# Cached index keys: five gather buffers, transposed keys in other areas, own scores ahead of the last gate steps, eight gate steps ahead of the stage

**Profiler page.** One profiled execution on the slowest core, in us unless ns is written; L12 is line 12 of the kernel. 1 busy time (PEld: TensorE's weight loads), 2 busy tenths in 40 slices (PEclk: granted clock), 3 DMA queues, 4 the chain that ended last, 5 costly groups with the idle time before them and its releaser, 6 DMA issues.

```text
span 2011.3 us, 37098 instructions
## 1 busy us (share of the span) xinstructions
PE 1825.3 (91%) x15484; PEld 1543.9 (77%) x15484; DVE 897.0 (45%) x1725; ACT 602.3 (30%) x1014; POOL 227.0 (11%) x290
## 2 busy tenths in 40 slices
PE   3999989979999999789977999999989769999996
PEld 2888866877888888677666888888877458888885
DVE  4422235213467788765312344444443555542224
ACT  6212235221223223134346322222222242322232
POOL 7500003750000000020310000000002200000000
PEclk8999989988999999899989999999999889999998
DMA  6333330432333333322331122222235425453343
GB/s 209 95 106 86 101 107 28 128 108 58 100 104 84 104 96 92 84 70 58 87 86 43 48 55 55 58 72 58 58 82 146 141 75 158 139 155 107 92 122 144
DMA packets 306629, 190.98 MB, mean 95 GB/s; under 512 B 12639, under 2 KB 293472, under 8 KB 304802
## 3 DMA queue, kind: packets, MB, share of 16 engines
q1 hardware_dynamic: 267046, 153.72, 27.9%
q10 hardware_dynamic: 33588, 23.14, 3.6%
q0 software_dynamic: 5888, 12.60, 2.1%
HBM read 170.59 MB, written 19.03 MB: 94 GB/s over the span
## 4 chain that ended last, share of the span: by engine, by line
PE 75%; DVE 10%; ACT 5%; POOL 4%; issue 3%; SPq 1%; DMA 1%; ACTq 0%; DVEq 0%; POOLq 0%
PE pj L544 59%; POOL UB L452 4%; PE mb L832 2%; PE mb L825 2%; DVE wsp L1287 2%; ACT wsp L980 1%; PE pj L782 1%; DVE idx L1372 1%; PE mb L841 1%; DVE hT L1310 1%; PE pj L717 1%; PE mb L699 1%; PE mb L895 1%; SPq L318 1%; PE mb L883 1%
## 5 line engine op out<-in xcount | busy, mean ns | idle before, releaser
L544 PE MATMUL pj<-hT,wsp 128*128 128x260 f16 x8832 | 1067.3, 276 | 8.7 <-ACT kIT L1003 3.1
L544 PEld LDWEIGHTS pj<-hT,wsp 128*128 128x128 f16 x8832 | 864.9, 99 | 164.1 <-issue 27.8
L1287 DVE SCALAR_TENSOR_TENSOR wsp<-raw,wsp 128x2048 f16<-128x2048 f32 x124 | 284.1, 2291 | 296.4 <-ACT wsp L980 294.0
L544 PE MATMUL pj<-UB,wsp 128*128 128x260 f16 x2304 | 266.3, 275 | 9.0 <-DVE UB L1744 5.8
L980 ACT ACTIVATE wsp<-raw 128x2048 f16<-128x2048 f32 x124 | 236.1, 1904 | 122.5 <-DMA raw<-in_w_pb_dram 89.7
L544 PEld LDWEIGHTS pj<-UB,wsp 128*128 128x128 f16 x2304 | 224.0, 97 | 46.6 <-DVE UB L1744 7.3
L452 POOL DMA_INDIRECT UB<-in_cache_kidx_dram,off_i x128 | 141.9, 1109 | 289.0 <-PE mb L626 230.2
L544 PE MATMUL pj<-UA,wsp 128*128 128x260 f16 x768 | 93.0, 279 | 4.2 <-DVE idx L1774 4.2
L544 PEld LDWEIGHTS pj<-UA,wsp 128*128 128x128 f16 x768 | 76.0, 99 | 18.8 <-issue 5.3
L1003 ACT ACTIVATE UA<-pj 128x520 f32 (+1 forms) x28 | 16.8, 601 | 220.1 <-PE pj L544 181.5
L1676 DVE COPY UA<-mb 128x512 f32<-128x512 f32 x48 | 33.2, 692 | 102.7 <-PE mb L832 102.7
(11 more groups left out here) (394 smaller groups left out, 1766.6 us busy)
## 6 DMA issues: line engine op xcount, KB each, us to landing
raw<-in_w_in_dram SPq DMA_DIRECT2D x92, 1024.0 KB, 5.6
raw<-in_w_o_dram SPq DMA_DIRECT2D x16, 1024.0 KB, 6.1
idx<-in_state_ssm_dram ACTq DMA_DIRECT2D x32, 256.0 KB, 2.9
raw<-in_w_pa_dram SPq DMA_DIRECT2D x16, 512.0 KB, 4.7
raw<-in_w_pb_dram SPq DMA_DIRECT2D x16, 512.0 KB, 5.8
gates<-kIT ACTq DMA_DIRECT2D x16, 260.0 KB, 2.0
idx<-gates SPq DMA_DIRECT2D x16, 260.0 KB, 2.9
UA<-in_x_prompt_dram SPq DMA_DIRECT2D x4, 1024.0 KB, 10.7
```

Source lines behind the costliest of these rows:

```text
L544: m = te.matmul(pj[pair][:, half, 0:HALF], wsp[:, slot, ws, k0 + k, :], rhs[:, k, xs, half * HALF:half * HALF + HALF], start=(k == 0 and w ...
L1287: ve.scalar_tensor_tensor(out=wsp[:, slot, 1, :, :].rearrange("p k n -> p (k n)"), in0=raw[:, slot, :, :].rearrange("p k n -> p (k n)"), s ...
```

**Timings so far.**

| what | us |
|---|---|
| median of 3 runs | 2014.22 (2008.2 to 2018.63) |
| the profiled execution: its time, its span | 2013.09, 2011.3 |
| TensorE matmul busy | 1825.3 (91%) |
| VectorE, ScalarE, GpSimd busy | 897.0, 602.3, 227.0 |
| chain that ended last: TensorE; GpSimd's key gathers (L452) | 75%; 4.1% of the span |

**Task.**

```python
def indexer_scores(q_idx, w_idx, k_idx):
    s = jnp.einsum('bthd,bld->bthl', q_idx.astype(jnp.float32), k_idx.astype(jnp.float32)) * IDX_DIM ** -0.5
    return jnp.einsum('bthl,bth->btl', jax.nn.relu(s), w_idx.astype(jnp.float32)) * IDX_HEADS ** -0.5

def dsa_sample(...):
    kidx_past = cache_kidx[layer, page_table].reshape(B, PAST_LEN, IDX_DIM).astype(k_idx.dtype)
    kidx_all = jnp.concatenate([kidx_past, k_idx], axis=1)
    ...
    scores = jnp.where(causal[None], indexer_scores(q_idx, w_idx, kidx_all), -jnp.inf)
    _, sel = lax.top_k(scores, n_sel)
    ...
# mixer_layer: the merge gates gA, gB are further columns of the same projection h @ w_in
    merged = jax.nn.sigmoid(ga) * y_a + jax.nn.sigmoid(gb) * y_b
```

**Patch.** Five gather buffers in place of three; the transposed keys go to eight pieces of 512 columns in other areas, one of which holds the relus of the prompt's scores, so ScalarE now waits for the prompt's sums. Eight of the 128 gate steps move ahead of the stage: six between the transposes and small matmuls before the prompt's scores, two behind the prompt's scores. The own scores stand behind the last sample's scores, ahead of the last eight gate steps, in another PSUM bank, and VectorE's last `lo` of the stage moves behind the first count.

```diff
-        kraw = [... for x in (4608, 6656, 2 * T)]
-        kTp = [UBf[:, 8704 + 2048 * i:10752 + 2048 * i]... for i in range(2)]
+        kraw = [... for x in (4608, 6656, 2 * T, 8704, 10752)]
+        kTq = [[UBf[:, x:x + 512] for x in row] for row in ((12800, 13312, 13824, 14336), (14848, 15360, 15872, 3584))]
...
-                if b >= 3:
-                    pool.wait_ge(kp_ps, 4 * (b - 2))
+                if b >= 5:
+                    pool.wait_ge(kp_ps, 4 * (b - 4))
                 for c in range(16):
-                    g.indirect_dma_start(out=kraw[b % 3][:, c, :], ...).then_inc(kraw_in[b % 3], 16)
+                    g.indirect_dma_start(out=kraw[b % 5][:, c, :], ...).then_inc(kraw_in[b % 5], 16)
...
                 m.then_inc(kv_ps, 1)
+                if t:
+                    gate_part(1)
             te.matmul(mb[2][:, 0:64], swap[:, :], ...).then_inc(q_swap, 1)
+            gate_part(1)
             pe.wait_ge(w_x, 1)
             te.matmul(mb[3][:, 0:P], ones[0:NS, :], ...).then_inc(q_swap, 1)
+            gate_part(1)
...
+            gate_part(2)
             pe.wait_ge(idx_relu, 48)
...
             kidx_T(0)
             for b in range(NS):
                 if b + 1 < NS:
                     kidx_T(b + 1)
                 kidx_score(b)
-                gate_part(8 if b + 1 < NS else 16)
-            pe.wait_ge(proj_evac, G_C)
-            for b in range(NS):
-                m = te.matmul(pj[1][:, 0, 16 * b:16 * b + 16], ...)
-            m.then_inc(ks_ps, 1)
+                if b == NS - 1:
+                    pe.wait_ge(ks_sum, NS - 1)
+                    for r in range(NS):
+                        m = te.matmul(pj[0][:, 0, 16 * r:16 * r + 16], ...)
+                    m.then_inc(ks_ps, 1)
+                gate_part(8)
             pe.wait_ge(ks_sum, NS + 1)
...
             act.wait_ge(kv_out, 32 * 5 + 16 * 5)
+            act.wait_ge(idx_acc, 48)
...
-                    lo(b % 2, G_H + b + 3)
+                    if b < NS - 1:
+                        lo(b % 2, G_H + b + 3)
...
             ve.tensor_reduce(part, ge3, AX, ALU.add).then_inc(cnt_part, 1)
+            lo(1, G_H + 10)
             dve.wait_ge(cnt_all, 1)
```

More of the change, by code:

```diff
@@ L146, in build @@
         wa16 = UBf[:, 15872 - 1536:15872].bitcast(F16).rearrange("p (s k n) -> p s k n", s=2, k=KT)
-        kraw = [UBf[:, x:x + 2048].rearrange("p (c d) -> p c d", c=16) for x in (4608, 6656, 2 * T)]
-        kTp = [UBf[:, 8704 + 2048 * i:10752 + 2048 * i].rearrange("p (c d) -> p c d", c=16) for i in range(2)]
+        kraw = [UBf[:, x:x + 2048].rearrange("p (c d) -> p c d", c=16) for x in (4608, 6656, 2 * T, 8704, 10752)]
+        kTq = [[UBf[:, x:x + 512] for x in row] for row in ((12800, 13312, 13824, 14336), (14848, 15360, 15872, 3584))]
         rel = UBf[:, 12800:14848].rearrange("p (r n) -> p r n", r=4)
@@ L240, in build @@
         idx_ps, idx_relu, idx_acc, idx_mask = sem("idx_ps"), sem("idx_relu"), sem("idx_acc"), sem("idx_mask")
-        off_done, kraw_in = sem("off_done"), [sem(f"kraw_in{i}") for i in range(3)]
+        off_done, kraw_in = sem("off_done"), [sem(f"kraw_in{i}") for i in range(5)]
         kp_ps, kp_sb, ks_ps, ks_sum = sem("kp_ps"), sem("kp_sb"), sem("ks_ps"), sem("ks_sum")
@@ L448, in _ @@
                     pool.wait_ge(parT_ps, 22)
-                if b >= 3:
-                    pool.wait_ge(kp_ps, 4 * (b - 2))
+                if b >= 5:
+                    pool.wait_ge(kp_ps, 4 * (b - 4))
                 for c in range(16):
-                    g.indirect_dma_start(out=kraw[b % 3][:, c, :], out_offset=None, in_=kidx_rows,
+                    g.indirect_dma_start(out=kraw[b % 5][:, c, :], out_offset=None, in_=kidx_rows,
                                          in_offset=bass.IndirectOffsetOnAxis(ap=off_i[:, 16 * b + c:16 * b + c + 1].bitcast(U32), axis=0),
-                                         ).then_inc(kraw_in[b % 3], 16)
+                                         ).then_inc(kraw_in[b % 5], 16)
             for t in range(1, TT):
@@ L616, in _ @@
                           kIT[lo:lo + 64, 0:P * (t + 1)], start=True, stop=True).then_inc(idx_ps, 1)
+            gate_part(2)
             pe.wait_ge(idx_relu, 48)
             def kidx_T(b):
-                pe.wait_ge(kraw_in[b % 3], 256 * (b // 3 + 1))
+                pe.wait_ge(kraw_in[b % 5], 256 * (b // 5 + 1))
                 for q in range(4):
@@ L625, in kidx_T @@
                     for u in range(4):
-                        m = te.transpose(mb[q][:, u * P:u * P + P], kraw[b % 3][:, 4 * q + u, :], ident[:, :])
+                        m = te.transpose(mb[q][:, u * P:u * P + P], kraw[b % 5][:, 4 * q + u, :], ident[:, :])
                     m.then_inc(kp_ps, 1)
@@ L635, in kidx_score @@
                 for c in range(16):
-                    m = te.matmul(pj[0][:, b % 2, 32 * c:32 * c + 32], kTp[b % 2][:, c, :], qblk[:, b, :],
+                    m = te.matmul(pj[0][:, b % 2, 32 * c:32 * c + 32], kTq[b % 2][c // 4][:, (c % 4) * P:(c % 4) * P + P], qblk[:, b, :],
                                   start=True, stop=True)
@@ L643, in _ @@
                 kidx_score(b)
-                gate_part(8 if b + 1 < NS else 16)
-            pe.wait_ge(proj_evac, G_C)
-            for b in range(NS):
-                m = te.matmul(pj[1][:, 0, 16 * b:16 * b + 16], kIT[0:64, NP + b:NP + b + 1].broadcast_to([64, P]),
-                              qblk[0:64, b, 0:16], start=True, stop=True)
-            m.then_inc(ks_ps, 1)
+                if b == NS - 1:
+                    pe.wait_ge(ks_sum, NS - 1)
+                    for r in range(NS):
+                        m = te.matmul(pj[0][:, 0, 16 * r:16 * r + 16], kIT[0:64, NP + r:NP + r + 1].broadcast_to([64, P]),
+                                      qblk[0:64, r, 0:16], start=True, stop=True)
+                    m.then_inc(ks_ps, 1)
+                gate_part(8)
             pe.wait_ge(ks_sum, NS + 1)
@@ L1060, in _ @@
                     act.wait_ge(kp_ps, 4 * b + q + 1)
-                    sc.activation(kTp[b % 2][:, 4 * q:4 * q + 4, :].rearrange("p a b -> p (a b)"), mb[q][:, :],
+                    sc.activation(kTq[b % 2][q], mb[q][:, :],
                                   ACT.Copy).then_inc(kp_sb, 1)
@@ L1383, in _ @@
                     dve.wait_ge(ks_sum, b + 1)
-                    lo(b % 2, G_H + b + 3)
+                    if b < NS - 1:
+                        lo(b % 2, G_H + b + 3)
                 else:
                     link(ve.scalar_tensor_tensor(out=wsum[:, 0:P].rearrange("p (b h) -> p b h", h=IH),
-                                                 in0=pj[1][:, 0, 0:P].rearrange("p (b h) -> p b h", h=IH), scalar=0.0,
+                                                 in0=pj[0][:, 0, 0:P].rearrange("p (b h) -> p b h", h=IH), scalar=0.0,
                                                  in1=wbc[:, :, :], op0=ALU.max, op1=ALU.mult))
```

**Predicted.** TensorE, and behind it GpSimd issuing gathers, were taken to bound the stage of cached keys. Terms 10.6 + 1.4 + 5.5 + 5.3 = 22.8 us, plus another microsecond or two, gave 1990 us, range 1981 to 1999.

**Outcome.** Faster: a run takes 1.1% less time than it did.

| what | before | after |
|---|---|---|
| median, us | 2014.03 (2008.19 to 2018.63, 6 runs) | 1993.26 (1988.48 to 1994.55, 6 runs) |
| ratio, 95% interval | | 0.9893 [0.9879, 0.9906] |
| the profiled execution: time, span | 2013.09, 2011.3 | 1988.48, 1986.7 |
| TensorE matmul busy | 1825.3 (91%) | 1821.5 (92%) |
| chain that ended last: TensorE, GpSimd | 75%, 4% | 80%, 0% |

The kernel became 20.8 us faster by the medians, 21.5 us by the ratio; 1990 us within 1981 to 1999 had been forecast. The two profiled executions lie 24.6 us apart, since that of after is the fastest of its six.

A forecast was written before the change was run, and what follows sets the result against it.

The forecast's parts named there:

- The gathers: Stage of cached index keys: five buffers let samples 3 and 4 be gathered early, ending TensorE's waits of 10.6 us.
- slow restart: Behind the long wait for gathered keys: 12 matmuls ran in 2.81 us against 1.4 us, giving another 1.4 us.
- The steps ahead: Eight gate steps leave the stage, taking out 5.5 us, and fall where TensorE waits for ScalarE or VectorE.
- another microsecond or two: Evacuation of a gate tile now hides behind scores, worth this much beyond the sum of 22.8 us.
- The tail: End of the stage: with own scores ahead, the 7.3 us gap shrinks by about 5, entered as 5.3 us.
- The other side: First tiles: 32 early gathers, 43 us of issuing, collide with weight loads and starve TensorE; then about 2017 us.

**Why the prediction was right, and which of its terms were not.**

**The main cause.** TensorE sets the time of the stage of the cached keys and of the tiles behind it, and the change took waits and work away from TensorE there. In the traces of the two kernels the stretch from the first transpose of cached keys to the second count of the search behind the stage shrank from 169.85 to 145.22 us, by 24.6 us: 15.5 us of waits (10.6 us for gathered keys, 4.9 us in the chain of evacuation, remainder, own sums and count at the end, 1.5 us at tile boundaries, against 1.5 us of new waiting for the prompt's sums), 5.2 us of gate steps that now run ahead, and 3.9 us of rows at the lower clock. The traced execution of the changed kernel, 1988.48 us, is the fastest of its six, so these parts sum to more than the 20.8 us between the medians. Undone one at a time, the three parts cost 6.6 us (gathers held back, 1999.87 us), 8.9 us (steps back in the stage, 2002.11 us) and 4.7 us (own scores and remainder in their old places, 1997.96 us) against 1993.26 us: each is a gain of its own, and 20.2 us together match the 20.8 us of the whole. How exactly they add up is not shown: a second set of four executions of the changed kernel, on another chip, had a median of 1988.93 us, and against that each part costs 4.3 us more. And that the total came out near the forecast (22.8 us and a microsecond or two) is partly luck, since two terms missed in opposite directions: the gathers gave 3 to 5 us less than forecast, the steps ahead about 3 us more.

**The gathers.** The forecast said that early gathers of two samples would end the waits of 10.6 us and a slow restart of 1.4 us behind them, 12 us together. The mechanism is right: with the change the last gather went out at 389.5 us (394 had been worked out), the last sample was wanted at 428.5 us (425), and no wait for gathered keys was left. The size is the term that failed: holding the gathers back again cost 6.6 us by the medians and 8.5 us by the ratios, and the five buffers alone gave the old kernel about 9 us (2005.73 us, ratio 0.9955 [0.9940, 0.9969]). With the gathers held back, waits of 7.0 us returned and not 10.6, since TensorE, having waited 4.85 us for the sample before, came later to the last one. The wait had been read from one execution. It is only the slack between two paces, that of GpSimd (1.35 us a gather) and that of TensorE, and in a second trace of the old kernel it was 4.43 us: TensorE came to the last sample at the same time, having lost in slow rows what it had lost in the first wait before, and the data came 4.4 us sooner. The forecast also left out the new wait of 1.5 us, which follows from laying transposed keys over the relus: ScalarE's copy started at 327.00 us, right behind the last of the prompt's sums on VectorE. It shows in full only where the first transposes ran at full clock; with the five buffers alone they ran slowly and no such wait is seen.

**The steps ahead.** The eight gate steps set ahead were forecast at 5.5 us, the price of eight steps, with their new places free. The places are free: from ScalarE's weight conversion in front of the first copy of the layer's own keys to the first transpose of cached keys both traces show 45.05 us (280.45 to 325.50, 279.19 to 324.24), and TensorE's waits on the way fell from 10.1 to 6.4 us. But taking the steps back cost 8.9 us by the medians, and 12.2 us of the stretch in the traces. Beside 5.4 us of work, two things came back. Tile boundaries stood in front of key transposes again, where six waits of 0.35 to 0.41 us show. And the first sixteen transposes took 3.18 us in place of 1.97, at a granted clock of 0.59 in place of 1.00 (all four traces with the steps ahead show 1.97 us; of four without them, three are slow and one is not); that cost next to nothing, as the wait behind them for the copy of the keys fell from 1.54 to 0.33 us. The rest, 4.4 us in this one trace, was slow rows elsewhere, and that the steps ahead prevent those is not shown. The forecast's "another microsecond or two" for evacuation behind scores is the tile boundaries: 1.5 us of waits in the kernel before, none after.

**The tail.** Breaking up the gap of 7.3 us behind the last gate step was forecast at 5.3 us; putting own scores and remainder back cost 4.7 to 6 us. That the size came out is in part luck. The own scores were counted at 2 us and took 3.27 us, with 48 slow matmuls behind (7.46 us, not 5.53); on the other hand the first tile behind the old gap ran slowly, 12.63 us in the chain and not 10.75, and that went with the gap. And the forecast had the own scores in the chain, but in the kernel before VectorE's own sums (L1386) follow the weight conversion on ScalarE (L980) and the remainder on VectorE (L1287), and the own scores, 476.19 to 478.15 us, run beside these. The timeline of before (start us, us, what, count, wait):

```profile
476.03 1.90 ACT L980 ACTIVATE wsp<-raw 128x2048 f16<-128x2048 f32 x1
478.04 2.29 DVE L1287 SCALAR_TENSOR_TENSOR wsp<-raw,wsp 128x2048 f16<-128x2048 f32 x1 [11.97 <-ACT wsp L980]
480.25 0.28 DVE L1386 SCALAR_TENSOR_TENSOR UB<-pj,wbc 128x128 f32<-128x128 f32 x1
482.30 0.57 PE L654 MATMUL mb<-srt,ones 128*128 128x8 f32 x2 [4.16 <-DVE srt L1404]
```

So the remainder's place, behind the count, matters as well as that of the own scores. By these rows the remainder moved alone would give about 2.1 us, an estimate (480.25 less 478.15 us); the two moves were only undone together, so their shares are not shown.

**The other side.** The early gathers were feared to starve the first tiles of weights. They did not: the chain shows 204.06 us for 1824 matmuls of those tiles in both traces. And the tiles behind passed the gain on: the traces lie 24.0 us apart at the start of the next tile and 24.6 us at the end.

**Two behaviours behind these terms.** Behind the longer wait of the kernel before, 8.7 us for gathered keys, the granted clock was 0.50, the lower of its two levels (1.2 and 2.4 GHz), and 12 matmuls took 2.81 us where they take 1.50 us at the full clock. That a wait for data lets the clock of TensorE fall, so that the work behind it starts slowly, is what the Trainium skill, "TensorE: Matmul & The Clock Gate", section "HAM oscillation — how this bites in real kernels", says; the trace agrees. And a gather's instruction is put at 0.94 us by the trace, while the data of the last one released TensorE 5.77 us after its start; the pace of issue, 1.35 us each, and the landing are what TensorE waits for. The Trainium skill, "Perfetto Trace Analysis", section "DMA Instruction — SWDGE (GPSIMD)", says that the profiled interval of such a DMA covers making its descriptors and not moving the data; the trace agrees.

**What to carry to other kernels.**

A wait for data that has a pace of its own is not a fixed saving: read it from two executions, since whatever delays the waiting engine ahead of it is paid out of the wait. Price work that moves into idle places by undoing it, because it also changes where tile boundaries fall and which waits show. A chain of short steps through several engines at the end of a stage, here 7.3 us, is worth breaking up: look up which steps lie on it, put what the next engine needs ahead of the last block of work that does not need it, and move off it the work that nothing waits for yet.

**What was not expected of the hardware.**

TensorE's granted clock fell to its lower level for 3 to 4 us at a time in the middle of the stage with no wait ahead, three times in the trace of after, at about 1.65 us each, and for longer at its end, at 3.2 us. In this stage f32 transposes and scores alternate with f16 steps; over the 340 us of f16 tiles behind it the mean granted clock was 1.00. What in the mixture lets the clock fall stays open, as no run varied it. The windows view of after, at the end of the stage and behind it (length of the window; busy us and count of TensorE, its weight loads, VectorE, ScalarE and GpSimd; granted clock, DMA share, GB/s):

```profile
444.50:448.00 3.50, 3.50 (x34) 3.50 (x32) 0.00 (x0) 0.00 (x0) 0.00 (x0) 1.00 1.08 290
448.00:451.30 3.30, 3.30 (x19) 3.22 (x18) 1.38 (x2) 0.00 (x0) 0.00 (x0) 0.57 0.06 12
451.30:455.00 3.70, 3.70 (x19) 2.60 (x19) 1.72 (x9) 0.00 (x0) 0.00 (x0) 0.50 0.00 0
455.00:458.60 3.60, 3.60 (x33) 3.08 (x32) 0.00 (x0) 0.00 (x0) 0.00 (x0) 0.96 0.00 0
458.70:469.40 10.70, 10.70 (x99) 9.27 (x98) 5.08 (x10) 2.40 (x2) 0.00 (x0) 1.00 0.45 125
```

The clock falls as the f32 scores of the last sample end and is back within the eight steps.
